# A hybrid decoder layer on eight cores: new order of the small work in the 68 SSD slots

## The edit

Six things are put elsewhere in the order, all in the SSD slots:

- the S5 remultiplication and history run a slot sooner (slot in+2 instead of in+3; VectorE does it ahead of the evictions of that slot);
- the group norms' scalings run behind the evictions of the slot instead of ahead of them, and the norm of the sample tokens has a buffer `rss` of its own;
- ScalarE runs an Activate of one column (`touch`) at places where the function changes, so that the table is loaded there;
- the sample convolution and gate jobs move from slot 15 to the end of slot 14, and a gate job goes ahead of two convolutions;
- the differences of a group's second chunk move from slot 1 to slot 0;
- the second exponent of a slot runs ahead of the copy of the state (`hb_act`).

```diff
     def diffs(K):
...
         if s == 0:
-            return [K]
-        return [[K, K + 1], [K + 1, K + 2], [], []][(s - 1) % 4]
+            return [K], [K + 1]
+        if s == 1:
+            return [], [K + 1]
+        return [([K], [K + 1]), ([K + 1], [K + 2]), ([], []), ([], [])][(s - 1) % 4]
...
-            add_jobs((K_, 1), *((r_[0:2], r_[3:5], [c_[0], c_[1], z_[0]], [c_[3], z_[1]])[ph]))
+            add_jobs((K_, 1), *((r_[0:2], r_[3:5], [z_[0], c_[0], c_[1]], [c_[3], z_[1]])[ph]))
...
-            add_jobs((K_, 1), *(([sa] + r_[0:2], r_[3:5], [sb_, sc, c_[0], z_[0]], [z_[1], c_[3]])[s_ - 13]))
+            add_jobs((K_, 1), *(([sa] + r_[0:2], r_[3:5], [z_[0], c_[0]], [c_[3], z_[1]])[s_ - 13]))
...
+        if s_ == 14 and g_ < 3:
+            add_jobs((K_, 2), ("convs", g_ + 1, 0, 0), ("zs", g_ + 1, 0, 0))
...
     def s5_slot_pool(K):
...
-            if K == s5_in(i) + 3:
+
+    def s5_hist_pool(K):
+        for i in range(16):
+            if K == s5_in(i) + 2:
                 pool.wait_ge(sem("rem"), 2 * i + 2)
...
             s5_slot_pool(K)
             if K < NK_:
                 htmp_pool(K)
+            s5_hist_pool(K)
...
         elif kind == "ssq":
             n = tok(tt)[1]
-            if m:
-                act.wait_ge(sem("scl"), m)
+            if m == 0:
+                act.wait_ge(sem("dst"), 240)
+            elif tt == 0:
+                if m > 4:
+                    act.wait_ge(sem("scl"), m - 4)
             else:
-                act.wait_ge(sem("dst"), 240)
-            act.activation(out=rs[:, 0:n], in_=bank[:, 0:n], func=AF.Ln, bias=epsc[:, 0:1], scale=1.0 / 384).then_inc(sem("a_act"), 1)
+                act.wait_ge(sem("scl"), m - 1 if m % 5 == 0 else m)
+            rb = rss if tt == 0 else rs
+            act.activation(out=rb[:, 0:n], in_=bank[:, 0:n], func=AF.Ln, bias=epsc[:, 0:1], scale=1.0 / 384).then_inc(sem("a_act"), 1)
...
+    def touch(K, n, func):
+        k = 2 * (K // 2 % 4) + n
+        act.activation(out=tcol[:, k:k + 1], in_=epsc, func=func)
+
+    def table_act(K):
+        s = K % 17
+        ahead = [func for k, part, func in ((K, 1, AF.Exp), (K + 1, 0, AF.Silu)) if any(gelu_at(i) == (k, part) for i in range(16))]
+        if s and (s - 1) % 4 == 1 and s != 14:
+            touch(K, 0, AF.Gelu_apprx_tanh if ahead else AF.Silu)
+        if s and (s - 1) % 4 == 3:
+            touch(K, 0, AF.Gelu_apprx_tanh if ahead else AF.Exp)
...
             run_jobs_act(js[1:])
+            for k in d2:
+                exp_act(k)
             if 1 <= K <= NK_:
                 hb_act(K - 1)
-            for k in d[1:]:
-                exp_act(k)
             run_jobs_act(jobs_at.get((K, 2), []))
+            if K < NK_ - 8:
+                table_act(K)
             s5_state_act(K)
...
+
+    def s5_rem_dve(K):
+        for i in range(16):
             if K == s5_in(i) + 2:
                 dve.wait_ge(sem("scan"), i + 1)
...
-            if s in (7, 11, 15) and K < NK_:
-                scale_dve(5 * g + (s - 7) // 4)
-            if g and s == 2 and K < NK_:
-                scale_dve(5 * (g - 1) + 3)
-            if g and s == 3 and K < NK_:
-                scale_dve(5 * (g - 1) + 4)
+            s5_rem_dve(K)
             for j in jobs_at.get((K, 3), []):
...
                     s5_job_dve(*j)
+            if s in (7, 11, 15) and K < NK_:
+                scale_dve(5 * g + (s - 7) // 4)
+            if g and s == 2 and K < NK_:
+                scale_dve(5 * (g - 1) + 3)
+            if g and s == 3 and K < NK_:
+                scale_dve(5 * (g - 1) + 4)
```

More of the change, by code:

```diff
@@ L209, in build @@
     hsb = [cv.get([128, 384], BF16) for _ in range(2)]
+    tcol = cv.get([128, 8], F32)
+    rss = sqs[:, 2, 256:384].bitcast(F32)
     cv = Carver(28672, 32768)
@@ L536, in diffs @@
         if K >= NK_:
-            return []
+            return [], []
         if s == 0:
-            return [K]
-        return [[K, K + 1], [K + 1, K + 2], [], []][(s - 1) % 4]
+            return [K], [K + 1]
+        if s == 1:
+            return [], [K + 1]
+        return [([K], [K + 1]), ([K + 1], [K + 2]), ([], []), ([], [])][(s - 1) % 4]
     def s5_in(i):
@@ L1082, in sq_pool @@
             pool.wait_ge(sem("dst"), 240)
+        elif n % 5 == 0:
+            pool.wait_ge(sem("scl"), n)
         o_ = om[4][:, 3 * g:3 * g + 3, :] if tt == 0 else oms[tt - 1]
@@ L1235, in ssd_pe @@
         for K in range(NK_ + 4):
-            d = diffs(K)
+            d1, d2 = diffs(K)
             js = jobs_at.get((K, 1), [])
-            for k in d[:1]:
+            for k in d1:
                 diff_pe(k)
@@ L1292, in job_act @@
             n = tok(tt)[1]
-            if m:
-                act.wait_ge(sem("scl"), m)
-            else:
-                act.wait_ge(sem("dst"), 240)
-            act.activation(out=rs[:, 0:n], in_=bank[:, 0:n], func=AF.Ln, bias=epsc[:, 0:1], scale=1.0 / 384).then_inc(sem("a_act"), 1)
+            if m == 0:
[3 more added lines that the diff above has]
+                    act.wait_ge(sem("scl"), m - 4)
+            else:
+                act.wait_ge(sem("scl"), m - 1 if m % 5 == 0 else m)
+            rb = rss if tt == 0 else rs
+            act.activation(out=rb[:, 0:n], in_=bank[:, 0:n], func=AF.Ln, bias=epsc[:, 0:1], scale=1.0 / 384).then_inc(sem("a_act"), 1)
             act.wait_ge(*evac(i))
-            act.activation(out=rs[:, 0:n], in_=rs[:, 0:n], func=AF.Exp, scale=-0.5).then_inc(sem("rsd"), 1)
+            act.activation(out=rb[:, 0:n], in_=rb[:, 0:n], func=AF.Exp, scale=-0.5).then_inc(sem("rsd"), 1)
         elif kind == "glu":
@@ L1322, in gelu_act @@
                 act.activation(out=V, in_=Yb, func=AF.Gelu_apprx_tanh).then_inc(sem("gelu"), 1)
+                ph = (K % 17 - 1) % 4
+                if K % 17 and ph >= 2:
+                    touch(K, 1, AF.Exp if part else AF.Silu)
     def free_tile_act(g, tt):
@@ L1550, in scale_dve @@
             o_ = ox(g, tt, j, 0, N)
-            i = dve.scalar_tensor_tensor(out=o_, in0=o_, scalar=hgc[:, 12 + 3 * g + j:13 + 3 * g + j], in1=rs[:, 0:N], op0=ALU.mult, op1=ALU.mult)
+            i = dve.scalar_tensor_tensor(out=o_, in0=o_, scalar=hgc[:, 12 + 3 * g + j:13 + 3 * g + j], in1=(rss if tt == 0 else rs)[:, 0:N], op0=ALU.mult, op1=ALU.mult)
         i.then_inc(sem("scl"), 1)
```

## The program it belongs to

```python
def mixer(h, ...):
    proj = (h @ w_in).astype(f32)
    u, z, xbc, dt_raw = jnp.split(proj, ...)
    y5, s5_re1, s5_im1 = s5_scan(u..., s5_re0, s5_im0, ...)        # x_t = abar x_{t-1} + B u_t, y = Re(C x) + D u
    v = jax.nn.gelu(y5.reshape(b, l, S5_WIDTH))
    o5 = v * jax.nn.sigmoid(v @ s5_w_glu + s5_b_glu)
    conv = ssd_conv_b + sum(conv_w[k] * xbc_full[:, k:k + l] for k in range(SSD_CONV))
    xs, bm, cm = jnp.split(jax.nn.silu(conv), ...)
    dt = jax.nn.softplus(dt_raw + ssd_dt_bias)
    ys, ssd1 = ssd_chunked(xh, dt, a, bm, cm, ssd0)                # decay = exp(masked diff) per chunk of 128
    ys = (ys + ssd_d[:, None] * xh).reshape(b, l, SSD_WIDTH) * jax.nn.silu(z)
    yg = yg * lax.rsqrt(jnp.mean(yg * yg, axis=-1, keepdims=True) + EPS)
    o_ssd = yg.reshape(b, l, SSD_WIDTH) * ssd_norm
    out = jnp.concatenate([o5, o_ssd], axis=-1) @ w_out
```

## Baseline

| | before |
|---|---|
| time, median of 3 | 1837.97 us (1832.13 to 1977.58) |
| profiled execution's own time | 1847.03 us |
| its span, slowest core (7) | 1846.0 us |
| spans of the 8 cores | 1816.2 to 1846.0 us |
| TensorE matmul busy | 1700.8 us (92%) |
| VectorE, ScalarE, GpSimd busy | 906.4, 648.8, 553.5 us |
| SSD slots on that core | about 612 to 1200 us |

### Profiler output for the unedited kernel

The page is one execution under the profiler, slowest core; times in us unless marked ns, Lnnn a source line. Parts: engine busy times, 40 slices in busy tenths (PEclk is TensorE's granted clock), DMA queues, the critical chain, the costliest instruction groups (busy, mean ns, idle before and its releaser), DMA issues.

```text
span 1846.0 us, 32239 instructions; the slowest of 8 cores (1816.2 to 1846.0 us)
## 1 busy us (share of the span) xinstructions
PE 1700.8 (92%) x10193; PEld 853.7 (46%) x10193; DVE 906.4 (49%) x1788; ACT 648.8 (35%) x1116; POOL 553.5 (30%) x810
## 2 busy tenths in 40 slices
PE   5999999999998798799888979779999999999997
PEld 1454464564554344334333434334445556556545
DVE  3562333235542377677786666643254323333345
ACT  3421111113345466466565647702221111111343
POOL 1676110018736355444544443311010100100000
PEclk9999999999999899889898989989989999999999
DMA  9901615021264855535554467566060600600112
GB/s 194 191 25 47 103 24 80 1 37 42 64 152 131 146 114 124 127 89 127 124 119 97 114 116 143 116 204 150 9 103 1 104 1 1 103 1 1 42 42 106
DMA packets 129949, 162.18 MB, mean 88 GB/s; under 512 B 22172, under 2 KB 99964, under 8 KB 127980
## 3 DMA queue, kind: packets, MB, share of 16 engines
q1 hardware_dynamic: 105484, 104.44, 22.1%
q0 software_dynamic: 24304, 55.69, 17.6%
HBM read 160.73 MB, written 48.83 MB: 114 GB/s over the span
## 4 chain that ended last, share of the span: by engine, by line
PE 79%; DVE 6%; issue 6%; ACT 3%; DMA 3%; SPq 1%; POOL 1%; DVEq 0%; ACTq 0%; POOLq 0%
PE ps L403 17%; PE ps L437 16%; PE ps L430 16%; PE ps L1100 11%; PE ps L1620 6%; PE ps L1113 3%; PE ps L332 2%; DMA x<-xT 2%; PE ps L1833 1%; DVE h L340 1%; PE ps L1172 1%; PE ps L1213 1%; PE ps L1223 1%; PE ps L1192 1%; PE ps L1175 1%
## 5 line engine op out<-in xcount | busy, mean ns | idle before, releaser
L430 PE MATMUL ps<-h,arena 128*128 128x464 bf16 (+1 forms) x1760 | 358.8, 346 | 9.3 <-DVE h L340 6.5
L493 DVE TENSOR_TENSOR arena<-ps,arena 128x464 bf16<-128x464 f32 (+1 forms) x220 | 131.4, 597 | 468.4 <-PE ps L437 390.1
L437 PE MATMUL ps<-h,arena 128*128 128x464 bf16 (+1 forms) x1760 | 355.3, 345 | 0.0
L461 ACT ACTIVATE arena<-ps 128x464 f32<-128x464 f32 (+1 forms) x220 | 114.6, 522 | 649.0 <-PE ps L430 630.0
L403 PE MATMUL ps<-arena 128*128 128x464 bf16 (+1 forms) x1760 | 326.1, 344 | 3.8 <-DVE arena L493 2.3
L1100 PE MATMUL ps<-h,arena 128*128 128x512 bf16 (+1 forms) x1280 | 265.1, 361 | 18.8 <-DVE arena L1500 7.3
L477 DVE SCALAR_TENSOR_TENSOR x<-ps,x 128x464 f32<-128x464 f32 (+1 forms) x320 | 190.8, 598 | 121.9 <-PE ps L403 114.8
L430 PEld LDWEIGHTS ps<-h,arena 128*128 128x128 bf16 x1760 | 173.3, 99 | 160.2 <-issue 15.7
L403 PEld LDWEIGHTS ps<-arena 128*128 128x128 bf16 x1760 | 172.2, 98 | 150.4 <-issue 7.5
L437 PEld LDWEIGHTS ps<-h,arena 128*128 128x128 bf16 x1760 | 173.5, 99 | 145.5 <-issue 1.1
L1100 PEld LDWEIGHTS ps<-h,arena 128*128 128x128 bf16 x1280 | 110.2, 102 | 148.7 <-issue 53.6
(11 more groups left out here) (265 smaller groups left out, 2006.1 us busy)
## 6 DMA issues: line engine op xcount, KB each, us to landing
x<-esc SPq DMA_DIRECT2D x32, 384.0 KB, 7.3
x<-ssd SPq DMA_DIRECT2D x64, 192.0 KB, 5.3
ssds<-x SPq DMA_DIRECT2D x64, 192.0 KB, 3.7
arena<-ffn_wg POOLq DMA_DIRECT2D x22, 512.0 KB, 11.9
arena<-ffn_wu POOLq DMA_DIRECT2D x22, 512.0 KB, 14.2
arena<-ffn_wd POOLq DMA_DIRECT2D x22, 512.0 KB, 23.3
arena<-w_ssd POOLq DMA_DIRECT2D x8, 1024.0 KB, 15.2
x<-x_scr SPq DMA_DIRECT2D x8, 1024.0 KB, 17.3
```

The lines of the kernel that those rows point to most:

```text
L430: mm = pe.matmul(pg[:, :w], wg_s(b, fc)[:, kc * 128:(kc + 1) * 128], h[:, kc, t0:t0 + w], start=(kc == 0), stop=(kc == 7))
L437: mm = pe.matmul(pu[:, :w], wu_s(b, fc)[:, kc * 128:(kc + 1) * 128], h[:, kc, t0:t0 + w], start=(kc == 0), stop=(kc == 7))
L461: act.activation(out=sg[n % 2][:, :w], in_=ps[n % 2][:, :w], func=AF.Silu).then_inc(sem("sgd"), 1)
L493: dve.tensor_tensor(out=actb[T % 2][:, fc, :w], in0=ps[2 + n % 2][:, :w], in1=sg[n % 2][:, :w], op=ALU.mult).then_inc(sem("prod"), 1)
```

## Measured

The kernel now needs 1.3% less time.

| | before | after |
|---|---|---|
| times that enter the ratio | 1832.13 to 1837.97 us | 1811.02 and 1811.97 us |
| ratio after / before | 1 | 0.987 (0.983 to 0.991) |
| profile, span of core 7 | 1846.0 us | 1803.3 us |
| slots on core 7, first to last chunk transposed | 606.9 to 1201.0: 594 us | 598.0 to 1162.5: 564.5 us |
| table loads of ScalarE, 590 to 1214 us | 58 | 59 |

The change saves 1.3%, some 24 us. The two spans of core 7 differ by 43 us, more than the medians. The slots account for 30 us of that; the rest lies outside them, where nothing was changed and the granted clock of the first feed-forward half was 0.97 in one execution and 0.99 in the other.

A forecast was written before the change was run, and what follows sets the result against it. TensorE was taken to set the pace in the SSD slots, though not alone, its 78 us of idle time being the ceiling. Terms 12 + 6 + 6 - 4 = 20 us took 1838 to 1818 us, range 1799 to 1836 us.

The forecast's parts named there:

- Scalings behind the evictions: SSD slots: VectorE evictions no longer wait behind a 3.11 us scaling; about 12 of 26.4 us of TensorE waits won.
- the 26.4 us: SSD slots: TensorE's total wait for late VectorE evictions, in the shown rows of lines 1500 and 1507.
- Own buffer for the sample norm: Norms' logarithm, which waited for the scaling before it and held TensorE 8.4 us: about 6 us won.
- Tables ahead, earlier sample convolution and gate job ahead: ScalarE, busy 344.22 of 588 us, has room for these moves: 6 us won, estimated from what is left of 78 us.
- the S5 remultiplication ahead of evictions with the later state copy: SSD slots: remultiplication now ahead of the slot's evictions, and the state copy later; 4 us taken back.
- The matmuls themselves stay the same: TensorE in the SSD slots: matmuls fill 510.22 of 588 us and are unchanged, so only idle time can be won.
- the ceiling of 78 us of idle time: SSD slots: TensorE is idle 78 of 588 us, claimed as the most any reordering can win.
- The rival: SSD slots with a scaling: VectorE lacks slack, moved scalings delay TensorE's next product as much as saved; about 1845 us, no separate chance.

## Afterwards

### Why the prediction came out as it did

The forecast was 1818 us, 20 us less than before; the kernel after ran in 1811 us, some 24 us less. The main cause is the order of VectorE's instructions: the group norms' scalings ran just ahead of PSUM evictions that TensorE was waiting for. Moving them behind the evictions alone, in all slots but one of a group, made the kernel before 17 us faster (ratio 0.991, 0.988 to 0.993), and putting them ahead again in the kernel after gave back 16 of the 24 us.

- Scalings behind the evictions, counted at 12 us: the mechanism was right, the size too small. It measured 17 us. With this order alone the slots were 16 us shorter, on the cores whose traces hold every matmul: 10 us of that was idle time of TensorE, near the 12, and 6 us was matmul time (511 to 505 us), which the prediction put at nothing. What fell was above all the wait for the S5 output eviction, from 15.3 to 6.2 us. The S5 input eviction, 13.4 of the 26.4 us that the prediction laid to late evictions, waited little for the scalings: of its 13.8 us in all, 10.6 stayed. So that the 12 came near is in part luck. The prediction took half of the waits as won, on the ground that a delayed scaling pushes the next slot's transposed copy and product. The copy is indeed some 3 us behind its transposes now (849.93 against about 847 us), but TensorE's list has two jobs and a chunk's output in between, and no wait follows.
- Own buffer for the sample norm, counted at 6 us: it measured 6 us alone (ratio 0.997, 0.994 to 0.999), with the wait for the logarithm down from 14.0 to 5.9 us. It is also what lets the scaling of slot 2 go behind the evictions.
- Tables ahead, earlier sample convolution and gate job ahead, counted at +6 us, and the S5 remultiplication ahead of evictions with the later state copy, counted at -4 us: together +2 us was forecast and about nothing was measured, since scalings and buffer alone took 0.986 of before and the whole change 0.987. The single terms are not as they were thought. Putting the S5 work back a slot took 0.984 against 0.987, which does not tell it from nothing: the slot sooner took 4.5 us off the waits for the S5 input eviction and put 4.8 us on those for the squares on GpSimd. Part of the 4 us stood on the remultiplication being ahead of a slot's evictions, and there it was before too, a slot later. Without the loads ahead the ratio was 0.989, a few us at most. The places of the sample convolution, the gate jobs, the second chunk's differences and the second exponent were not run by themselves.
- "The matmuls themselves stay the same" holds for their number and failed for their time, which the ceiling of 78 us of idle time left out. Matmul busy time in the slots fell by 12 us on core 7 (516 to 504 us) and by 2 us on core 5 (510 to 508 us) for the same work. It hangs on the order of the scalings: with them ahead of the evictions again the kernel after took 509 to 517 us for the matmuls of its slots instead of 500 to 508 us, at a granted clock of 0.91 to 0.93 instead of 0.93 to 0.94, and about half of what was lost in the slots was this.
- The rival, in which VectorE has no slack and the moved scaling delays as much as it saves, ending at 1845 us, did not happen: with scalings behind evictions and the own buffer alone the kernel was 25 us faster.

The slots where the rest of the change gives its gains back can be named, and for one of them the part that does it. A slot is counted from its chunk's transposes to the next one's, in us, on core 5 of each kernel; kernels are before, the scalings-and-buffer part alone, the whole change, and the whole change with the S5 work a slot later again:

```
slots of the group            before           part alone       whole change     whole, S5 later
14 to 16 of groups 0, 1, 2    28.1 27.3 26.5   24.7 24.8 26.7   26.9 27.5 28.7   26.5 27.2 27.8
1 of groups 1, 2, 3           12.1 12.5 18.7   11.4 12.5 17.4   16.2 11.6 12.7   11.4 12.0 13.8
```

In slots 14 to 16, where the whole change puts the sample convolution and gate at the end of 14, it is 2.2 + 2.7 + 2.0 = 6.9 us slower than the part alone; in slot 1 of group 3 it is 4.7 us faster, in that of group 1 4.8 us slower. The last is the S5 shift's: with the S5 work a slot later this slot took 11.4 us again. The sample convolution's place was not run by itself, and what it costs stays open. One new wait can be read directly. In slot 11 of group 0 of the kernel after (core 7), the gate job now stands ahead of the convolutions, and its eviction follows right behind a table load and the Activate that asked for it:

```profile
693.82 1.28 ACT L1381 ACT_TABLE_LOAD   x1
...
695.12 0.20 ACT L1381 ACTIVATE x<-epsc 128x1 f32<-128x1 f32 x1
695.23 0.58 ACT L1302 ACTIVATE x<-ps 128x512 bf16<-128x512 f32 x1
...
696.05 1.07 PE L1125 MATMUL ps<-arena 128*128 128x512 bf16 x4 [1.86 <-ACT x L1302]
```

Slots 11 and 12 of this group, the second with the wait behind the scaling of slot 11, together took 18.8 us before and 18.1 us after on core 7.

The length of a load matters for such sums. The Trainium skill (ScalarE: Activation LUTs, What ACT_TABLE_LOAD costs) has about 1283 ns for the load, and with a drain of about 1380 ns some 2.66 us for each switch. The trace agrees with the first figure and not with the second: here the load is 1.28 us, it starts at 693.82, right where the Activate before it ends (693.16 + 0.64), and the next Activate, at 695.12, starts 1.30 us after the load's start. The measurement decides: 1.3 us a switch is the most that a load moved off the path can save.

### What to carry to other kernels

Where several kinds of work share PSUM banks in turn, look on the evicting engine for work that nobody waits for just ahead of an eviction that the matmul engine waits for, and exchange the two; before fearing that the delayed work pushes the next stage, count the matmul jobs that stand between. A buffer shared by consecutive norms ties their order: with one buffer the scaling of slot 2 could not go behind the evictions, and the second buffer was small. Where stalls of the matmul engine come with a lower granted clock behind them, count matmul time as well as idle time. When a change moves six things, time the one with the largest wait alone; here it gave as much as all six.

### What the runs showed of the hardware

A stall of TensorE cost more than its own length. Windows of core 7 of the kernel before, around the longest wait for an S5 output eviction (us, PE, PEld, DVE, ACT, POOL, granted clock, DMA share, GB/s):

```profile
1062.00:1066.00 4.00, 3.55 (x24) 1.46 (x24) 3.69 (x9) 0.48 (x1) 2.75 (x4) 1.00 0.42 68
1066.00:1071.50 5.50, 0.03 (x1) 0.00 (x0) 5.40 (x10) 0.00 (x0) 4.65 (x4) 0.91 1.06 178
1071.50:1075.20 3.70, 3.65 (x14) 1.18 (x14) 3.70 (x5) 3.22 (x3) 2.28 (x1) 0.50 1.03 175
```

The granted clock was 1.00 ahead of the stall; after 5.5 us with one matmul it was 0.50, which is 1.2 of 2.4 GHz. The first eight matmuls behind it show the price:

```profile
1071.55 3.57 PE L1100 MATMUL ps<-h,arena 128*128 128x512 bf16 x8 [5.52 <-DVE arena L1507]
```

Eight of the same form take 1.89 us at full clock (at 847.75 in the kernel after), so this stall cost 5.5 us and at least another 1.7 us behind it. A shorter stall did it too: after 2.35 us of waiting, at 861.93 in the kernel before, the granted clock was 0.50 for 3.41 us, and four matmuls of 128x512 took 1.91 us instead of 1.02. This is the kind of time by which matmul busy time changed between the kernels while the number of matmuls stayed. The Trainium skill (TensorE: Matmul & The Clock Gate, What's actually happening) says that the throttled clock is the default and that activity releases it; this trace agrees, with 1.00 before the stall and 0.50 after it.
